# Attention units of long and short query tiles alternate; products of the decode rows run in 32-column strips

## What was changed

Attention units no longer run tile by tile: four units of tile 7 come first, then one unit of tiles 0 to 3 and one of tiles 7 down to 4 alternate. The pieces of the decode rows stay at the same unit numbers. Semaphore counts that followed the old order use look-up lists. The states that `V` reads are first copied into contiguous rows, ten pairs by VectorE and six by ScalarE; six of the sixteen results are moved out by ScalarE, with their addend put in by a product with the identity. In the tail, scores and value products of the decode rows write strips of 32 PSUM partitions with 32 stationary columns; the value products have the weights of the softmax as the stationary operand and are transposed afterwards. Most of `gS`, the sums `ss`, and the splitting of the first output-projection operands stand before the last gathers.

```diff
+def tile_units(i):
+
+    out = [(i, 0, 0, 0, 4 * (i + 1))]
+    for h in range(NH):
+        out.append((i, h, 1, 0, P * (i + 1)))
+        k0 = max(0, i - 4) * P
+        out.append((i, h, 2, k0, P * (i + 1) - k0))
+    return out
+
+
+APART = 4
+
+
 def attention_units():
 
-    out = []
-    for i in range(NT):
-        out.append((i, 0, 0, 0, 4 * (i + 1)))
-        for h in range(NH):
-            out.append((i, h, 1, 0, P * (i + 1)))
-            k0 = max(0, i - 4) * P
-            out.append((i, h, 2, k0, P * (i + 1) - k0))
+    long = [u for i in range(NT - 1, NT // 2 - 1, -1) for u in tile_units(i)]
+    short = [u for i in range(NT // 2) for u in tile_units(i)]
+    out = long[:APART]
+    for n, unit in enumerate(short):
+        out += [unit] + long[APART + n:APART + n + 1]
     return out
+
+
+def unit_places():
+
+    units = {u[0:3]: a for a, u in enumerate(attention_units())}
+    heads = [u[0:2] for u in attention_units() if u[2] == 1]
+    compressed = [u[0] for u in attention_units() if u[2] == 0]
+    return units, heads, compressed
...
 TAIL = [("glu", 0), ("gT", 0), ("gT", 1), ("gT", 2)] + [("n0", i) for i in range(4)]
 TAIL += [("glu", 1), ("gT", 3)] + [("n0", i) for i in range(4, NT)]
 TAIL += [("wT", b) for b in range(DB)] + [("gT", 4), "wS", ("gT", 5), ("glu", 2), "wP", ("gT", 6), "wO", ("gT", 7), ("glu", 3)]
-TAIL += [("gT", n) for n in range(8, 2 * DB)]
+TAIL += ["wU", ("gT", 8), ("gT", 9), ("ss", 0), ("ss", 1), "halves"] + [("gT", n) for n in range(10, 14)]
+TAIL += [("gS", 0, 2), ("gT", 14), ("gS", 2, 3), ("gT", 15), ("gS", 3, 4)]
+SELECTED = ["gP", "gO", "gU", "oT0", "oT1"]
 
 KV_AT = {4: 1, 8: 2, 13: 3, 18: 5, 22: 6, 26: 7}
 
 
-def unit_number(i, h, br):
-    return i * (2 * NH + 1) + (2 * h + br if br else 0)
-
-
 LAG = 3
+EARLY = 10
+ACT_PAIRS = range(5, NPAIR, 2)
...
+        state_rows = [at(c, 2, NC) for c in (45928, 46440, 46960, 47472, 47992, 48504, 42272, 43296, 43872, 44384)]
+        state_rows += [at(18464 + 5 * T + n * 2 * NC, 2, NC) for n in range(NPAIR - len(state_rows))]
...
+                if j < EARLY:
+                    pe.wait_ge(rows_early, j + 1)
+                else:
+                    pe.wait_ge(rows_late, j - EARLY + 1)
                 s = open_(("V", j))
+                if j in ACT_PAIRS:
+                    mm(s[:, 0:NC], ident[:, :], U2[:, j], True, False)
                 for part in range(2):
-                    ins = mm(s[:, 0:NC], CP[:, part, j, 1:5].rearrange("p k c -> p (k c)"), H[:, 0:NC, part, j],
-                             part == 0, part == 1)
+                    ins = mm(s[:, 0:NC], CP[:, part, j, 1:5].rearrange("p k c -> p (k c)"), state_rows[j][:, part],
+                             part == 0 and j not in ACT_PAIRS, part == 1)
...
+            def value_transposes(products, key, src):
+
+                read_out(pe, products)
+                s = open_(key)
+                for a in range(2):
+                    ins = tr(s[:, 160 * a:160 * a + P], src[:, a * P:(a + 1) * P])
+                ins.then_inc(filled, 1)
...
                     s = open_("wS")
-                    for b in range(DB):
-                        ins = mm(s[0:64, 0:512], qz[:, b], kTw[:, b], b == 0, b == DB - 1)
+                    for b in range(4):
+                        for a in range(2):
+                            ins = mm(s[32 * a:32 * a + 32, 0:512], qz[:, 4 * a + b, 32 * a:32 * a + 32], kTw[:, 4 * a + b],
+                                     b == 0, b == 3)
...
                     s = open_("wO")
-                    for b in range(DB):
+                    for a in range(2):
                         for j in range(4):
-                            ins = mm(s[:, b * 8:b * 8 + 8], wV[:, b, j], PTw[:, j, b * 8:b * 8 + 8], j == 0, j == 3)
+                            for q in range(4):
+                                ins = mm(s[32 * q:32 * q + 32, a * P:(a + 1) * P], PTw[:, j, 32 * a:32 * a + 32],
+                                         wV[:, 4 * a + q, j], j == 0, j == 3)
                     ins.then_inc(filled, 1)
+                elif key == "wU":
+                    value_transposes("wO", key, wU)
+                elif key[0] == "ss":
+
+                    c = key[1]
+                    pe.wait_ge(sq_ready, 2)
+                    open_(key)
+                    for n in range(2 - c):
+                        for k in range(4):
+                            c0 = (2 * c + n) * CH
+                            ins = mm(chunked(key)[:, n], ones[:, :], SQ[:, k, c0:min(TC, c0 + CH)], k == 0, k == 3)
+                    ins.then_inc(filled, 1)
+                elif key[0] == "gS":
+
+                    b0, b1 = key[1:]
+                    read_out(pe, ("gT", 2 * b1 + 7))
+                    s = open_("gS")
+                    for b in range(b0, b1):
+                        for half in range(2):
+                            for a in range(2):
+                                ins = mm(s[32 * a:32 * a + 32, half * 512:half * 512 + 4 * SK],
+                                         qz[:, 4 * a + b, 32 * a:32 * a + 32],
+                                         kTs[:, 4 * a + b, 4 * half:4 * half + 4].rearrange("p r c -> p (r c)"), b == 0, b == 3)
+                    if b1 == 4:
+                        ins.then_inc(filled, 1)
 
             for key in TAIL:
                 sample_tail(key)
...
-            for n in range(2 * DB - 4, 2 * DB):
-                read_out(pe, ("gT", n))
-            s = open_("gS")
-            for b in range(DB):
-                for half in range(2):
-                    ins = mm(s[0:64, half * 512:half * 512 + 4 * SK], qz[:, b],
-                             kTs[:, b, 4 * half:4 * half + 4].rearrange("p r c -> p (r c)"), b == 0, b == DB - 1)
...
-            for n in range(2 * DB):
-                b, g = n // 2, n % 2
-                c = b * 8 + 4 * g
-                for r in range(ROWS):
-                    ins = mm(s[64 * g:64 * g + 64, c:c + 4], Vs[0:SK, n, r], PTs[0:SK, r, c:c + 4],
-                             r == 0, r == ROWS - 1)
+            for a in range(2):
+                for g in range(2):
+                    for r in range(ROWS):
+                        for q in range(4):
+                            ins = mm(s[32 * q:32 * q + 32, a * P + g * HD:a * P + (g + 1) * HD], PTs[0:SK, r, 32 * a:32 * a + 32],
+                                     Vs[0:SK, 2 * (4 * a + q) + g, r], r == 0, r == ROWS - 1)
             ins.then_inc(filled, 1)
+            value_transposes("gO", "gU", gU)
...
-            for h in range(NH):
-                full(act, ("bt", h))
-                free(f(BT[:, h], slot(("bt", h))), ("bt", h))
+            act.wait_ge(s5_states, 1)
+            for j in range(EARLY, NPAIR):
+                f(state_rows[j], H[:, 0:NC, :, j].rearrange("p c a -> p a c")).then_inc(rows_late, 1)
+            for j in range(NPAIR):
+                if j in ACT_PAIRS:
+                    key = ("V", j)
+                    full(act, key)
+                    for l in range(L4):
+                        ins = f(yF[32 * (j % 4):32 * (j % 4) + 32, j // 4, l:T:L4], slot(key)[32 * l:32 * l + 32, 0:NC])
+                        free(ins, key) if l == L4 - 1 else own.step(ins)
+                if j >= 8:
+                    h = j - 8
+                    full(act, ("bt", h))
+                    free(f(BT[:, h], slot(("bt", h))), ("bt", h))
...
+            full(dve, "cproj")
+            dve.wait_ge(kv_stored[0], 16 * (2 * 4 + 2))
+            dve.wait_ge(kv_stored[1], 16 * (2 * 4 + 2))
+            dve.wait_ge(rows_saved, 64)
+            for j in range(EARLY):
+                v.tensor_copy(state_rows[j], H[:, 0:NC, :, j].rearrange("p c a -> p a c")).then_inc(rows_early, 1)
...
             for j in range(NPAIR):
+                if j in ACT_PAIRS:
+                    continue
...
+            def gated_units(m):
+
+                for c in range(2):
+                    read_out(dve, ("glu", m, c))
+                tt(oF[:, m], oF[:, m], yF[:, m]).then_inc(oF_ready, 1)
+
+            def weights_lo(n):
+
+                item, it = split[n]
+                dve.wait_ge(w_hi, n + 1)
+                size = group_size(item)
+                wh, wl = parts_at(n)
+                tt(wl[:, 0:size], wRaw[:, it % NS, 0:size], wh[:, 0:size], ALU.subtract).then_inc(w_lo, 1)
+
             for i in range(4):
                 output_features(i)
+            gated_units(0)
             selected_values(3)
             for i in range(4, NT):
                 output_features(i)
+            gated_units(1)
             for n in (4, 5):
                 selected_values(n)
             full(dve, "wS")
             softmax_in(Pw[0:64].rearrange("p (j c) -> p j c", j=4), slot("wS")[0:64, 0:512].rearrange("p (j c) -> p j c", j=4),
                        V64[:, 1:WIN + 1].rearrange("p (c j) -> p j c", j=4), "wS")
             softmax_out(2, Pw[0:64]).then_inc(pw_ready, 1)
-            for n in range(6, 2 * DB):
```

(142 more changed lines are left out.)

2 lines of the change are left out of this document (removed).

## What the kernel has to compute

```python
# parameters: T=1024 prompt rows, DB=8 decode rows with 4096 past rows each; 8 heads of 64, 2 kv heads
q, kv_c, kv_s, kv_w, gates, u = project(h, w_in)           # dense, 1024 x 1816 columns
# prompt, per query tile of 128 and head:
o_c, p = cmp_attention(q, blocks, qpos, table)             # keys = weighted sums of 32 rows each
o_s = softmax(q.k/8 + bias, causal) @ v                    # selection covers every block at 1024 rows
o_w = softmax(q.k/8 + bias, causal, last 512) @ v          # window branch
o_nsa = g0*o_c + g1*o_s + g2*o_w
# decode rows: compressed branch over a paged cache, top-k picks 16 blocks, selected rows are
# gathered from the second paged cache, and the window branch reads a 512-row buffer
idx, valid = select_blocks(p, qpos)
kv_past = pool_r[layer, phys, jp % bpp, :, :, gi, :]
# S5: diagonal complex state, h_t = a h_(t-1) + B u_t, y = Re(C h) + D u, then
g = gelu(y);  o_ssm = g * sigmoid(g @ glu_w + glu_b)
m = concat(rmsnorm(o_nsa), rmsnorm(o_ssm)) @ w_out         # then cross-attention and SwiGLU
```

## Baseline

| what | value |
|---|---|
| time, median of three runs | 2157.81 us |
| time of the profiled execution | 2150.13 us |
| its span | 2148.3 us |
| TensorE busy | 1956.2 us (91%) |
| VectorE busy | 971.5 us (45%) |
| ScalarE busy | 623.4 us (29%) |
| mean granted clock of TensorE | 0.936 |

### Profiler output for the unedited kernel

The page is one execution under the profiler, slowest core; times in us unless marked ns, Lnnn a source line. Parts: engine busy times, 40 slices in busy tenths (PEclk is TensorE's granted clock), DMA queues, the critical chain, the costliest instruction groups (busy, mean ns, idle before and its releaser), DMA issues. The chain is left out here.

```text
span 2148.3 us, 29286 instructions
## 1 busy us (share of the span) xinstructions
PE 1956.2 (91%) x11780; PEld 1697.0 (79%) x11780; DVE 971.5 (45%) x2337; ACT 623.4 (29%) x1228; POOL 142.1 (7%) x211
## 2 busy tenths in 40 slices
PE   6799899777899998868999889989999999999996
PEld 5486555376788887656996667989999999999996
DVE  6937962656777654405223355333131323232225
ACT  4022111423444554523224236311111111111122
POOL 2000011211110000120000220000000000000000
PEclk9899999768999998966998999999999999999997
DMA  6050030333333001970311211112021111111102
GB/s 167 21 169 11 25 113 0 130 116 115 124 124 122 2 1 38 229 165 30 119 59 59 99 49 30 30 59 59 30 60 40 50 40 57 33 56 42 50 21 79
DMA packets 126845, 151.77 MB, mean 71 GB/s; under 512 B 12896, under 2 KB 110352, under 8 KB 120536
## 3 DMA queue, kind: packets, MB, share of 16 engines
q1 hardware_dynamic: 110648, 72.33, 11.5%
q0 software_dynamic: 14336, 72.24, 11.0%
q10 hardware_dynamic: 1728, 5.34, 0.7%
HBM read 141.75 MB, written 12.32 MB: 72 GB/s over the span
## 5 line engine op out<-in xcount | busy, mean ns | idle before, releaser
L749 PE MATMUL PS<-A 128*128 128x64 f32 (+14 forms) x3568 | 679.0, 351 | 32.2 <-issue 15.4
L749 PEld LDWEIGHTS PS<-A 128*128 128x128 f32 (+4 forms) x3568 | 489.3, 191 | 206.6 <-issue 87.8
L1590 ACT ACTIVATE A<-PS 128x256 f32<-128x256 f32 (+17 forms) x371 | 194.8, 541 | 389.6 <-PE PS L749 345.9
L753 PE MATMUL PS<-ident,A 128*128 128x128 f32 (+6 forms) x1462 | 226.5, 298 | 87.4 <-ACT A L1590 29.2
L753 PEld LDWEIGHTS PS<-ident,A 128*128 128x128 f32 (+6 forms) x1462 | 179.8, 149 | 121.5 <-issue 23.8
L2099 DVE TENSOR_TENSOR A<-A 128x16 f32<-128x16 f32 (+14 forms) x285 | 214.9, 762 | 108.2 <-ACTq L1910 58.6
L749 PE MATMUL PS<-hH,wL 128*128 128x384 f32 (+1 forms) x1056 | 226.4, 320 | 1.2 <-DVE hL L2099 1.2
L749 PE MATMUL PS<-hH,wH 128*128 128x384 f32 (+1 forms) x1056 | 226.1, 319 | 0.0
L749 PE MATMUL PS<-hL,wH 128*128 128x384 f32 (+1 forms) x1056 | 225.7, 319 | 0.0
L1590 ACT ACTIVATE A<-A,st 128x640 f32<-128x640 f32 (+9 forms) x149 | 116.8, 784 | 225.5 <-DVE st L2532 215.0
L2099 DVE TENSOR_TENSOR wL<-wRaw,wH 128x1024 fp32r<-128x1024 f32 (+2 forms) x76 | 82.2, 1082 | 205.7 <-ACT wH L1590 205.6
(11 more groups left out here) (280 smaller groups left out, 1929.4 us busy)
## 6 DMA issues: line engine op xcount, KB each, us to landing
wRaw<-in_ffn_wi SPq DMA_DIRECT2D x44, 512.0 KB, 3.8
wRaw<-in_ffn_wo SPq DMA_DIRECT2D x28, 384.0 KB, 3.0
A<-in_cache_mem_kv POOLq DMA_DIRECT2D x16, 512.0 KB, 3.9
A<-in_x_prompt SPq DMA_DIRECT2D x8, 512.0 KB, 7.2
A<-in_w_in SPq DMA_DIRECT2D x8, 512.0 KB, 9.5
A<-in_xkv SPq DMA_DIRECT2D x8, 512.0 KB, 3.9
A<-bias_by_distance POOLq DMA_DIRECT2D x8, 512.0 KB, 3.8
A<-out SPq DMA_DIRECT2D x16, 256.0 KB, 5.3
```

Source lines behind the costliest of these rows:

```text
L749: return nc.tensor.matmul(out, lhsT=lhsT, rhs=rhs, start=start, stop=stop, skip_group_check=True)
L753: return nc.tensor.transpose(out, in_, ident[b:b + n, b:b + n])
L1590: return a_.activation(out, in_, func, **kw)
```

## Forecast, written ahead of the run

It took TensorE to bound the kernel. Savings of 45 us in the attention stage, 18 in the tail and 4 in the state products sum to 67 us, from 2157.81 to 2091 us, between 2058 and 2126 us.

## Measured

Run time stayed within half a per cent, down by 0.43%.

The changed kernel takes 2145.89 us (median of 14 runs) against 2154.05 us before: a ratio of 0.9957, 95% interval 0.9939 to 0.9974. It is 8 us faster, where 67 were forecast. The span of the profiled execution went from 2148.3 to 2146.7 us.

What follows compares the result with a forecast made beforehand.

Steps and rivals of the forecast that it cites:

- The alternation: Attention stage: long units fill the gaps of short ones, work unchanged; 462 us become 417 us, 45 us less.
- the tail: Decode rows' tail: 28 us less behind the last gather, net of some 10 us lost cover, gives 18 us.
- the state products: State stretch paced by VectorE's 27.9 us of moves: six of sixteen go to ScalarE, 4 us less.
- The failed step: Attention stage: 372 us of TensorE work at full speed, at about 92% busy at best, takes 417 us.
- The rival in the prediction: Attention stage: exposed VectorE and ScalarE chains keep its length, gathers come 15 us later: 2172 us; chance of slower 0.04.
- The 462 us: Attention stage: the length taken for it before the change, holding 372 us of TensorE work at full speed.
- The gaps of the short tiles: Attention stage, 425 to 550 us: TensorE busy 99.25 of 125 us at clock 0.74; long units would fill these gaps.
- a rise was forecast: Attention stage: with gaps filled the clock should stay up, though some reduced clock in places was allowed for.
- a forecast of 28: Tail behind the last gather: scores, sums and reciprocal moved ahead, fewer and overlapping value products: 28 us less.
- cover lost to the short units after the index: Tail: short units behind the index hide less of the 18.2 us gather wait; some 10 us of cover go.
- One count: Tail: the decode rows' value products would be 128 instead of 256.

## Looking back

### Why the prediction was wrong

**What it said.** The alternation would shorten the attention stage by 45 us, the tail would give 18 us and the state products 4 us: 2091 us, between 2058 and 2126 us. Measured were 2145.89 us, a ratio of 0.9957 (interval 0.9939 to 0.9974). The sign was right and the size an eighth.

**The main cause.** The new tail and state part are worth about 39 us: with the attention units put back in tile order and all else of the change kept, the kernel took 2113.16 us, 0.9819 of before. The new unit order takes most of this back: alone in the kernel before, it made it slower, 2180.73 against 2150.74 us on the same chip. It does so because of the order of two instructions on ScalarE. In each step ScalarE first takes the exponential of unit a, then copies the transposed weights of unit a-2 out of PSUM. Two units apart in a strict alternation means that both are long in every second step. The copy of a long unit (0.90 us for 896 columns) stands behind a long exponential (0.83 us) and what that waits for, while TensorE has only short units' scores and transposes to fill the time before the value products that need the copy. In one such step of the changed kernel the copy began 1.2 us after its transposes were done, and for 0.4 us of that ScalarE stood idle, as the exponential ahead of the copy had still to wait for VectorE. With the copy put ahead of the exponential, and nothing else changed, TensorE's waits of products for ScalarE fell from 33.0 to 1.8 us, the stage from 469.1 to 403.7 us and the time to 2076.61 us. The same swap took 31.9 us off the stage in tile order, so about half of the 65.4 us is a cost of both orders and the other half, 33.5 us, is what the alternation made of it.

**The failed step: busy time averaged over the mix.** The prediction multiplied TensorE's busy time by its clock, 372 us of work in 462 us, and divided by a share of 92 to 95% read from a stretch where long units followed each other. That alternation leaves the work as it is was right: 355 us in the stage after the change against 349 before. The share was not transferable: TensorE was busy 398.9 of 469.1 us, 85%, at a clock of 0.89. Among long units a late copy has another long unit's scores and transposes beside it, and all waits of products for ScalarE were 11.3 us in the stage before; among alternating ones it has those of short units, and the waits were 33.0 us. The step looked at totals per engine (VectorE 294 us of 462) and never asked, step by step, which instruction of ScalarE stands ahead of the one that TensorE needs. The rival in the prediction named this way, chains of VectorE and ScalarE exposed in the in-order queue, but had it only cancel the stage's gain; the stage got 31.6 us longer. The 462 us were also read too wide: the last scores of the kernel before start at 861.7 us, so 25 us of them belong to what follows, and from first to last scores there are 437.5 us.

**That mixing can pay is right, but for little.** With two short and two long units in turn a long exponential and a long copy no longer share a step, and the stage took 428.5 us. With the copy first, tile order took 411.9 us and alternation 403.7 us: 8 us from the mixing, not 45. The gaps of the short tiles are filled as forecast: with the copy first TensorE was busy 97.9 us at a clock of 0.77 from 425 to 550 us in tile order, and 110.5 us at 0.95 with the units mixed. Where tile order has only long units, mixing loses: from 700 to 800 us TensorE was busy 97.5 us at 0.97 in tile order and 94.2 us at 0.92 mixed. The swap alone does nothing for those gaps. In tile order the two shortest tiles took 104.9 us with the copy last and 104.0 us with the copy first, and 30.9 of the 31.9 us came from the longer tiles.

**The clock.** The granted clock of the stage was 0.90 before and 0.89 after, where a rise was forecast. It was 0.93 in both arrangements of mixed units that waited less (two and two, and one and one with the copy first), and 0.90 in tile order with the copy first, so with the copy out of the way it was higher with the units mixed. The Trainium skill, in "TensorE: Matmul & The Clock Gate", section "What's actually happening", says that "the default state is throttled, and activity releases the throttle"; among the mixed orders the trace agrees in the direction, with 70.2 us of idle time at 0.89, and 48.7 us (428.50 less 379.82) and 36.0 us (403.70 less 367.72) at 0.93. The total of idle time does not order the clocks of all runs, though: in tile order, with the new tail, the stage had 45.0 us of idle time (443.80 less 398.80) and a clock of 0.87. How much of the stage is the clock's and how much the waits' own wasn't separated.

**The tail was under-sized.** From the issue of the last gather to the output projection there are 40.4 us where there were 67.1: 26.7 us less, against a forecast of 28. The forecast took 10 us off for cover lost to the short units after the index, and this term failed. TensorE's waits for the gathered rows are longer in the new order (17.6 against 10.8 us in tile order, both with the new tail), but the way is not. From the index to the output projection it took 175.4 us before (848.1 to 1023.5) and takes 142.0 us after (878.9 to 1020.9), against 143.3 us in tile order with the new tail. From the last scores on it was 133.1 against 129.7 us, with the copy first 127.7 against 131.2 us, and with the old tail 161.1 against 161.8 us: no loss shows. The tail's gain is 28.7 us, not 18. One count was wrong on the way: the value products are 128, with 256 records in the trace, before and after. They take 6.6 instead of 20.9 us because more of them overlap (a mean of 303 ns at one record in 26 ns, against 247 ns at one in 82 ns), not because they are fewer.

**The state part** gave 5.5 us, where 4 were forecast: the stage begins at 418.7 instead of 424.2 us. VectorE's moves of the results, 27.9 us for 45 between 375 and 430 us, are now shared: 14.1 us for 23 on VectorE and 12.4 us for 20 on ScalarE between 375 and 420 us. The products that the moves wait for changed too: those with 256 moving columns took 15.4 us for 32 and now take 9.3 us for 36, reading contiguous rows and at a clock of 1.00 instead of 0.86 (375 to 408 us). Which of these gave the 5.5 us was not separated.

What stays open: part of the 8 us gap between the medians, as the two profiled executions differ by 1.6 us in span. Neither an earlier index in the new order, which might start the last gathers sooner, nor two and two with the copy first was tried.

### What to carry to other kernels

When units of two sizes alternate through a software pipeline, write down for each engine which units share a step: a lag of two in a period of two puts long beside long on that engine. On an in-order engine put first the instruction whose consumer is waiting, here the copy for the value products of the next step, and the one with slack, here an exponential whose transposes come two steps on, behind it. That paid in both orders here, 65.4 us of stage among alternating units and 31.9 us in tile order. A share of busy time read where equal units follow each other is no forecast for a mix.

### What the runs showed of the hardware

- **More products overlap in column strips.** The value products of the decode rows, 256 records of 64 moving columns on 32 stationary ones, had a mean of 303 ns each and took 6.6 us together, 26 ns per record; with 64 stationary and 4 moving columns they had 247 ns and 20.9 us, 82 ns per record. The clock was 0.52 before (994.2 to 1015.2 us) and 0.54 after (1004.1 to 1010.7 us). The Trainium skill, in "TensorEngine Tiling (Array Packing)", section "When to Use Tiling", gives four-fold column tiling for a stationary side of 32; the trace agrees with overlap, by a factor of 3.2 per record at nearly the same clock, though the operands' roles changed as well and no run isolates the strips. The scores, in two strips, went from 15.3 to 8.9 us.
- **State products were shorter from contiguous rows.** The state products read their 256 moving columns 32 floats apart before and from contiguous rows after. Their group went from 616 to 381 ns per record:

```profile
L749 PE MATMUL PS<-A 128*128 128x256 f32 x32 | 15.4, 616 | 0.8 <-DVE A L2099 0.8
```
```profile
L778 PE MATMUL PS<-A 128*128 128x256 f32 x36 | 9.3, 381 | 1.0 <-DVE A L2180 1.0
```

  The second group holds some other products too, the clock was 0.86 before and 1.00 after (375 to 408 us), and no run isolates the stride; this is a reading of the two traces.
- **ScalarE's order was worth more than the whole change.** Swapping the exponential and the copy in each step took 69 us off the changed kernel (2145.89 to 2076.61 us), with ScalarE busy only 197 of the 469 us of the stage.
